# Hybrid decoder layer: joint first transfers, products of ones, another order around x block 4 and in the last FFN tile

**Trace summary.** The page is one execution under the profiler, slowest core; times in us unless marked ns, Lnnn a source line. Parts: engine busy times, 40 slices in busy tenths (PEclk is TensorE's granted clock), DMA queues, the critical chain, the costliest instruction groups (busy, mean ns, idle before and its releaser), DMA issues.

```text
span 297.6 us, 5277 instructions; the slowest of 8 cores (292.9 to 297.6 us)
## 1 busy us (share of the span) xinstructions
PE 280.5 (94%) x1894; PEld 247.7 (83%) x1894; DVE 228.3 (77%) x469; ACT 150.3 (51%) x349; POOL 2.8 (1%) x8
## 2 busy tenths in 40 slices
PE   5399999898999999999999998999999999999993
PEld 1388888687798877888889998999999999999992
DVE  1488798999685979997798587887687677668474
ACT  4343514765765697846453344645353635454440
POOL 1000000000000000000000000000000000000001
PEclk9999999999999999999999999999999999999999
DMA  5999999999989981989989999999999999999202
GB/s 112 293 315 334 301 336 324 327 324 313 313 250 285 311 304 49 264 241 282 344 300 268 301 330 336 325 349 322 296 326 333 332 320 337 303 325 330 86 1 70
DMA packets 24219, 83.42 MB, mean 280 GB/s; under 512 B 2817, under 2 KB 3841, under 8 KB 24194
## 3 DMA queue, kind: packets, MB, share of 16 engines
q1 hardware_dynamic: 24194, 83.10, 88.3%
HBM read 82.56 MB, written 0.52 MB: 279 GB/s over the span
## 4 chain that ended last, share of the span: by engine, by line
PE 63%; DMA 16%; DVE 8%; ACT 5%; SPq 5%; issue 3%; DVEq 0%; ACTq 0%
PE ps L1203 27%; PE ps L1184 10%; PE ps L1443 9%; DMA x_raw<-xb 6%; DMA ring<-w 5%; DMA w_key<-w 5%; SPq L471 3%; PE ps L1212 3%; PE ps L1214 3%; PE ps L1213 3%; DVE ring L776 2%; PE ps L1290 2%; PE ps L1453 1%; PE ps L1273 1%; ACT x_hi L534 1%
## 5 line engine op out<-in xcount | busy, mean ns | idle before, releaser
L1203 PEld LDWEIGHTS ps<-h,ring 128*128 128x128 f32 x672 | 78.6, 190 | 1.6
L1203 PE MATMUL ps<-h,ring 128*128 128x132 f32 x672 | 78.9, 276 | 0.0
L776 DVE SCALAR_TENSOR_TENSOR ring<-ring,c_row 128x1024 f32<-128x1024 f32 x48 | 57.6, 1219 | 5.4 <-ACT c_row L511 3.2
L735 ACT ACTIVATE cgate<-ps,params 128x128 f32<-128x128 f32 x22 | 10.1, 458 | 53.5 <-PE ps L1203 49.6
L1124 DVE SCALAR_TENSOR_TENSOR cgate<-ps,params,cgate 128x128 f32<-128x128 f32 x44 | 15.4, 351 | 22.6 <-ACT cgate L735 21.8
L1146 DVE TENSOR_TENSOR wd_lo<-ring,wd_hi 128x1024 fp32r<-128x1024 f32 x22 | 27.0, 1226 | 5.0 <-ACT wd_hi L752 4.9
L752 ACT ACTIVATE wd_hi<-ring 128x1024 fp32r<-128x1024 f32 x22 | 23.0, 1046 | 0.0
L1443 PE MATMUL ps<-wd_hi,ff_hi 128*128 128x512 f32 x44 | 19.2, 436 | 0.5 <-ACT ff_hi L743 0.5
L1212 PE MATMUL ps<-wk_hi,xj_hi 128*128 128x512 f32 x32 | 13.6, 424 | 5.8 <-DVE wk_lo L794 5.8
L1443 PE MATMUL ps<-wd_hi,ff_lo 128*128 128x512 f32 x44 | 17.4, 395 | 0.0
L1443 PE MATMUL ps<-wd_lo,ff_hi 128*128 128x512 f32 x44 | 17.3, 392 | 0.0
(11 more groups left out here) (178 smaller groups left out, 573.8 us busy)
## 6 DMA issues: line engine op xcount, KB each, us to landing
ring<-w SPq DMA_DIRECT2D x124, 512.0 KB, 17.4
ring<-xr SPq DMA_DIRECT2D x5, 512.0 KB, 15.5
w_value<-w SPq DMA_DIRECT2D x4, 512.0 KB, 16.2
x_raw<-xb SPq DMA_DIRECT2D x4, 512.0 KB, 7.0
w_u<-w SPq DMA_DIRECT2D x4, 512.0 KB, 16.9
xj_raw<-xb SPq DMA_DIRECT2D x3, 512.0 KB, 17.1
w_key<-w SPq DMA_DIRECT2D x3, 512.0 KB, 18.8
rows<-xr SPq DMA_DIRECT2D x3, 512.0 KB, 9.7
```

What stands on the lines that cost most here:

```text
L735: a_.activation(runs(dst[f % 2][:, :]), own_rows(src), ACT.Identity, scale=c_("conv_w", 2 * 2 * FT + j, 2 * 2 * FT + j + 1), bias=c_("conv ...
L776: v_.scalar_tensor_tensor(out=src, in0=src, scalar=1.0, in1=c_row[:, :], op0=ALU.mult, op1=ALU.mult, accum_out=mod_sum[:, n:n + 1]).then_i ...
L1203: mm = t_.matmul(dst, raw(chunk, k), moving(k), start=(k == 0), stop=(k == KT - 1))
```

**Timings so far.**

- median of 3 runs: 298.12 us (298.01 to 298.48)
- profiled execution: 299.42 us, span of its slowest core (7) 297.6 us
- spans of the cores: 297.1, 295.8, 292.9, 296.4, 295.8, 297.1, 296.2, 297.6 us
- TensorE products, weight loads: 94%, 83% of the span
- VectorE, ScalarE, GpSimd: 77%, 51%, 1%
- DMA, mean: 280 GB/s, 83.42 MB
- chain that ended last: TensorE 63%, DMA 16%, VectorE 8%, ScalarE 5%, SyncE's issues 5%

**Reference program.**

```python
mod = silu(c) @ ada_w + ada_b            # six vectors: shift1, scale1, gate1, shift2, scale2, gate2
h = rmsnorm(x, norm1_g) * (1 + scale1) + shift1
u, q, k, v = split(h @ w_in)             # 512 columns each
y_pool = pool_mixer(u)                   # trailing means over 2, 4, 8, 16 rows, then a 128x128 map
o = rmsnorm(stick_breaking_attention(rmsnorm(q), rmsnorm(k), v))   # 8 heads of 64, strictly causal
x = x + gate1 * (concat(y_pool, o) @ w_out)
h2 = rmsnorm(x, norm2_g) * (1 + scale2) + shift2
gate, val = split(causal_conv3(h2 @ w_up))    # 2816 columns each
x = x + gate2 * ((silu(gate) * val) @ w_down)
```

**Change tried.** Four edits.

1. First transfers. x piece n and key piece n (n = 0, 1) are laid side by side on the host in a new array `xk` and come as one 128 x 1024 transfer into a buffer that lies where `k_rows` 0 to 3 are later (`LONE` = 2 pieces). ScalarE's and VectorE's x split reads from there. The first key evacuation waits until the two shift products that read those weights are done. The head tensor is loaded by ScalarE, ahead of its first table load.
2. The first modulation sum is made in two halves of 512 columns, each after its half of c; the first half's sum is added to the constant column before the second.
3. After the spreading of c, TensorE makes four products of a matrix of ones with 256 columns of ones, into a bank that is overwritten later.
4. ScalarE evacuates key blocks 0 and 1 before it converts x block 4, and 2 and 3 after it. In the last FFN tile the split of the down weight comes first on both engines; `s_down` is counted so that the same products are waited for. At the end VectorE gates all four quarters and then adds the residual of 2 and 3, GpSimd that of 0 and 1.

```diff
 def weight_stream():
-    s = [("ada", 0), ("xj", 0), ("wk", 0), ("ada", 1), ("xj", 1), ("wk", 1), ("wv", 0)]
+    s = [("ada", 0), ("wk", 0), ("ada", 1), ("wk", 1), ("wv", 0)]
...
+        ring += [at(f"x_and_key{n}", [P, CH], F32, k_at + 4 * CH * n) for n in range(LONE)]
...
         def joint_cols(n):
             ks = slice(PIECES[n][0], PIECES[n][-1] + 1)
-            return flat(xj_raw[:, ks, :]), flat(xj_hi[:, ks, :]), flat(xj_lo[:, ks, :])
+            src = raw(("wk", n))[:, 0:HALF] if n < LONE else flat(xj_raw[:, ks, :])
+            return src, flat(xj_hi[:, ks, :]), flat(xj_lo[:, ks, :])
...
             sp.dma_start(c_line[0:1, :], crow).then_inc(s_cb, 16)
-            sp.dma_start(head_sb[:, :], cb).then_inc(s_head, 16)
...
+                elif chunk[0] == "wk" and chunk[1] < LONE:
+                    src = xk[chunk[1]]
...
             pool.wait_ge(s_xrows, 2)
-            for j in (0, 2):
+            for j in range(2):
                 pool.wait_ge(s_fin, j + 1)
                 residual(g_, j).then_inc(s_rows[j], 1)
...
+            act.dma_start(head_sb[:, :], cb).then_inc(s_head, 16)
             act.preload_act_table_set("silu_and_others")
...
             def joint_high(n):
-                act.wait_ge(s_xj[n], 16)
+                act.wait_ge(*(arrived(("wk", n)) if n < LONE else (s_xj[n], 16)))
...
             def key_raw(b):
                 act.wait_ge(s_k, b + 1)
+                if b == 0:
+                    act.wait_ge(s_shk, LONE)
...
             own_squares()
+            key_raw(0)
+            key_raw(1)
             x_high(4)
-            for b in range(JOINT):
-                key_raw(b)
+            key_raw(2)
+            key_raw(3)
...
             for f in range(FT):
+                if f == FT - 1:
+                    wd_high(f)
                 conv_base(f, 0, up_ps(f, 0), cgate, s_gate)
                 if f:
                     ff_high(f - 1)
+                if f < FT - 1:
+                    wd_high(f)
...
-            dve.wait_ge(s_crow, 2)
-            scale_of(0)
+            dve.wait_ge(*arrived(("ada", 0)))
+            for h in range(2):
+                dve.wait_ge(s_crow, h + 1)
+                src = raw(("ada", 0))[:, HALF * h:HALF * h + HALF]
+                into = sum_half[:, :] if h == 0 else mod_sum[:, 0:1]
+                ins = v_.scalar_tensor_tensor(out=src, in0=src, scalar=1.0, in1=c_row[:, HALF * h:HALF * h + HALF],
+                                              op0=ALU.mult, op1=ALU.mult, accum_out=into)
+                if h == 0:
+                    chained(ins)
+                    chained(v_.tensor_scalar(modc[:, 0:1], sum_half[:, :], modc[:, 0:1], None, ALU.add))
+                else:
+                    ins.then_inc(s_adasum, 1)
+            gain_of(0)
...
             for f in range(FT):
+                if f == FT - 1:
+                    wd_low(f)
                 taps(f, 0, cgate)
                 if f:
                     ff_low(f - 1)
+                if f < FT - 1:
+                    wd_low(f)
...
-                dve.wait_ge(s_down, (FT - 1, FT + 1)[h])
+                dve.wait_ge(s_down, (FT - 1, FT)[h])
...
-            gated(0)
-            gated(1)
-            dve.wait_ge(s_fin, 2)
-            residual(v_, 1).then_inc(s_rows[1], 1)
-            gated(2)
-            gated(3)
-            dve.wait_ge(s_fin, 4)
-            residual(v_, 3).then_inc(s_rows[3], 1)
+            for j in range(QUARTERS):
+                gated(j)
+            for j in (2, 3):
+                dve.wait_ge(s_fin, j + 1)
+                residual(v_, j).then_inc(s_rows[j], 1)
...
+            def ones_squared(times, n):
+                for _ in range(times):
+                    t_.matmul(ps[:, VP, 0:P * n], ones[:, :], bc(ones[:, :], [P, n, P], 1), start=True, stop=True)
+
...
+            ones_squared(4, 2)
...
-                    if h or f == FT - 1:
+                    if f == FT - 1 or (h and f < FT - DOWN_LAG):
                         mm.then_inc(s_down, 1)
```

More of the change, by code:

```diff
@@ L135 @@
 ROWS_IN = ("x", "xj", "xr")
-W_ROWS = [c for c in STREAM if c[0] not in ROWS_IN and c != ("wk", 1)]
-W_ROW = {**{c: n for n, c in enumerate(W_ROWS)}, ("wk", 1): W_ROWS.index(("wk", 0))}
+W_ROWS = [c for c in STREAM if c[0] not in ROWS_IN and c not in (("wk", 0), ("wk", 1))]
+W_ROW = {c: n for n, c in enumerate(W_ROWS)}
 OWN_SLOT = {("xr", 5): 1, ("xr", 6): 0, ("xr", 7): 1, ("out", 0): 0, ("out", 1): 1}
@@ L142, with hybrid_layer @@
 KEY_HOMES = 8
-def hybrid_layer(nc, w, cb, crow, xb, xr, xo, first, par, tab, tab2, pw, out):
+def hybrid_layer(nc, w, cb, crow, xk, xb, xr, xo, first, par, tab, tab2, pw, out):
     with ExitStack() as ctx:
@@ L172, in hybrid_layer @@
         modc = new("modc", [P, 6 * KT])
+        sum_half = new("sum_half", [P, 1])
         gain = new("gain", [P, 2 * KT])
@@ L227, in hybrid_layer @@
         v_first = at("v_first", [P, HALF], F32, z_at + HEADS * HQ * 4 * 13)
-        ring += [at(f"w_key{n}", [P, HALF * len(ks)], F32, z_at + 4 * HALF * ks[0]) for n, ks in enumerate(PIECES)]
+        ring += [at(f"x_and_key{n}", [P, CH], F32, k_at + 4 * CH * n) for n in range(LONE)]
+        ring += [at(f"w_key{n}", [P, CH], F32, z_at + 4 * CH * (n - 1)) for n in range(LONE, len(PIECES))]
         ring += [at(f"w_value{j}", [P, CH], F32, z_at + 4 * CH * (KT // 2 + j)) for j in range(KT // 2)]
@@ L280, in hybrid_layer @@
         s_ownnorm, s_hown = sem("own_x_normed"), sem("h_own_ready")
-        s_xj, s_xin = [sem(f"joint_x_in{n}") for n in range(len(PIECES))], {b: sem(f"x_in{b}") for b in range(JOINT, NB)}
+        s_xj, s_xin = {n: sem(f"joint_x_in{n}") for n in range(LONE, len(PIECES))}, {b: sem(f"x_in{b}") for b in range(JOINT, NB)}
         s_xhi, s_xlo = sem("x_hi_ready"), sem("x_split")
@@ L743, in ff_high, with wd_high @@
                 a_.activation(ff_hi[f % (DOWN_LAG + 1)][:, :], ff[f % 2][:, :], ACT.Identity).then_inc(s_ffhi, 1)
[L745 to L748, removed]
+            def wd_high(f):
                 act.wait_ge(*arrived(("down", f)))
@@ L752, in _ @@
                 a_.activation(wd_hi[f % (DOWN_LAG + 1)][:, :], raw(("down", f)), ACT.Identity).then_inc(s_wdhi, 1)
+            for f in range(FT):
+                if f == FT - 1:
+                    wd_high(f)
+                conv_base(f, 0, up_ps(f, 0), cgate, s_gate)
+                if f:
+                    ff_high(f - 1)
+                if f < FT - 1:
+                    wd_high(f)
                 act.wait_ge(s_conv, 2 * f + 1)
@@ L1138, in ff_low, with wd_low @@
                                  ALU.subtract).then_inc(s_fflo, 1)
[L1140 to L1143, removed]
+            def wd_low(f):
                 dve.wait_ge(s_wdhi, f + 1)
@@ L1147, in _ @@
                                  ALU.subtract).then_inc(s_wdlo, 1)
+            for f in range(FT):
+                if f == FT - 1:
+                    wd_low(f)
+                taps(f, 0, cgate)
+                if f:
+                    ff_low(f - 1)
+                if f < FT - 1:
+                    wd_low(f)
                 if f in SUMS_IN_FFN:
@@ L1432, in up, with down @@
                 mm.then_inc(s_gate if half == 0 else s_val, 1)
-            def down(f, halves=range(2)):
+            def down(f, pieces=((0, 512), (512, 1024))):
                 pe.wait_ge(s_wdlo, f + 1)
@@ L1437, in down @@
                 parts = ((ff_hi, wd_hi), (ff_hi, wd_lo), (ff_lo, wd_hi))
-                for h in halves:
+                for lo, end in pieces:
+                    h = lo // 512
                     for j, (a, b) in enumerate(parts):
@@ L1461, in _ @@
                     down(f - DOWN_LAG)
-            for h in range(2):
+            for piece in ((0, 512), (512, 1024)):
                 for f in range(FT - DOWN_LAG, FT):
-                    down(f, (h,))
+                    down(f, (piece,))
 def tiles(a, k):
@@ L1507, in lay_out, with core_arrays @@
     first = np.eye(P, dtype=np.float32)
-    return w, head, crow, first, par, tab, pw
-def core_arrays(n, xT, par, tab):
+    return w, first_keys, head, crow, first, par, tab, pw
+def core_arrays(n, xT, first_keys, par, tab):
     last_a = n // 2
@@ L1518, in core_arrays @@
     joint = tiles(np.concatenate([xT[:, P * b:P * b + P] for b in block_of[:JOINT]], 1), KT)
-    xb = np.stack([joint[:, 2 * j:2 * j + 2, :].reshape(P, CH) for j in range(KT // 2)] +
+    xk = np.stack([np.concatenate([joint[:, k, :], first_keys[:, k, :]], 1) for k in range(LONE)])
+    xb = np.stack([joint[:, 2 * j:2 * j + 2, :].reshape(P, CH) for j in range(1, KT // 2)] +
                   [tiles(xT[:, P * b:P * b + P], KT).reshape(P, CH) for b in block_of[JOINT:NB]])
@@ L1552 @@
     from concourse.bass_utils import run_bass_kernel_spmd
-    w, cb, crow, first, par, tab, pw = lay_out(inputs)
+    w, first_keys, cb, crow, first, par, tab, pw = lay_out(inputs)
     xT = np.ascontiguousarray(np.asarray(inputs["x"])[0].T)
```

25 lines of the change are left out of this document (11 added, 14 removed).

**Effect.** About level: a run takes 0.42% less time than it did.

| | before | after |
|---|---|---|
| median of 13 executions each, run side by side | 298.48 us | 297.72 us |
| ratio, with its 95% interval | | 0.9958 (0.9941 to 0.9976) |
| profiled execution | 299.42 us | 297.72 us |
| span of its slowest core | 297.6 us (core 7) | 295.9 us (core 5) |
| spans of the cores | 292.9 to 297.6 us | 292.5 to 295.9 us |

The ratio of 0.9958 is 1.25 us of 298.48; the forecast was 1.06 us. Four of the 13 executions of the new kernel and none of those of before took 313 to 319 us, with two cores at a granted clock of 0.90; they stand in the median but not in the ratio, which is why the two medians are only 0.76 us apart.

The account below looks back on a forecast made before the run. The prediction took the DMA stream's position at some 73 us as the bound; 0.41 us from the stream's start plus 0.65 us from the tail made 1.06 us off 298.12, so 297.1 us, range 296.2 to 298.4.

Parts of the forecast that it names:

- What bounds the kernel: Up to 85 us: the DMA stream's position at some 73 us sets the end; later delays pass on one for one.
- The head's issue, 0.41 us: Start: ScalarE issuing the head tensor lets the first weight issue at 1.14 instead of 1.55 us, 0.41 us off the end.
- The joint pieces, nothing: Start: saved issues worth nothing, longer rows under 0.1 us; first product 0.15 to 0.25 us later, without effect on the end.
- fast start: Rival, first transfers: whole rows shorten the slow memory phase by 0.8 us more, giving 296.3 us; chance 0.10.
- Second key set near 16.8 us: Key products at the start: the second set waits for its remainder, so starts near 16.8 instead of 17.10 us, 0.3 us earlier.
- Sum in halves, ones, order around x block 4, nothing: Before the scores: each gains nothing at the end, although the order removes a 1.17 us TensorE stall.
- The query weight's wait stays and grows: TensorE at 73.05 us: its 1.43 us wait remains and grows, while the weight lands some 0.4 us earlier.
- The tail, 0.65 us: After the last gate base: earlier split starts the taps 0.48 us sooner; with gates before residuals, the last store 0.65 us sooner.
- Tail only: Rival: the slow memory phase at 4 to 8 us begins no earlier, only 0.65 us gained, 297.5 us; chance 0.15.
- Stream only: Rival, last residuals: each takes 0.72 to 0.80 us even alone, so only 0.41 us gained, 297.7 us; chance 0.10.
- The relief of 1.43 us: Rival, query weight: it was late for its issue, so TensorE's 1.43 us wait goes, giving 296.0 us; chance 0.05.
- Slower: Rival, first transfers: larger pieces in new arrays stretch the slow start, stream 1.9 us later, 298.9 us; chance 0.12.

Follow-up runs that it names:

- the other order of the stream: Changed kernel with the last query weight ahead of x row block 2, two pool weights ahead of block 3, ScalarE/VectorE steps moved to match: ratio 0.9916 to before.
- start only: Changed kernel with the old last tile and old order of gates and residuals: ratio 0.9985 to the kernel before, mean span 294.49 us.
- more bytes: Changed kernel plus one unused 512 KB transfer ahead of modulation weight 4, awaited before the first shift product: ratio 1.0004 to before, mean span 295.51 us.

**Why the prediction held, and which of its steps did not.**

**What bounds the kernel: held.** A delay at 85 us is passed on one for one: the stretch behind it is 99.15 to 99.18 us long in both kernels, the extra transfer costs 1.79 us for 1.65 us of bytes, and the other order of the stream, with TensorE's waits gone, gives 1.22 us. The passing on has a limit: with the scores at 80 us, 0.5 us of the lead is given back.

**The head's issue, 0.41 us: held in the mean of the cores** (0.45). The ratio of that kernel alone (0.9984 to 1.0014) can't tell it from nothing, and whether the gain is the issue itself or the head's rows that left the queue with it is open.

**The joint pieces, nothing: failed.** The step that failed is a term of the sum that was put at nothing: the saved issues were called worth nothing, and the whole rows stood only in the upper bound of 1.2 us and in the rival fast start. The runs show 0.38 us off the mean span for the pieces alone, and 236 to 259 instead of 178 to 208 GB/s from 4 to 8 us at much the same busy share. With the head's 0.41 that makes some 0.8 us, about half way from the forecast of 0.41 to the bound of 1.2. With it went "0.15 to 0.25 us later" for the first product: it is 0.6 us earlier on the mean of the cores, and in the changed kernel only core 5, the slowest, is behind the 12.05 that was worked out (12.58). The Trainium skill, page "DMA: Bandwidth & Descriptors", section "Why small descriptors are slow (HBM only)", had led to an estimate of under 0.1 us for the longer rows; the measured 0.38 us in the span and 0.8 us by 12 us are several times that, so that overhead alone does not account for the gain. What accounts for it stays open: fewer and longer rows, fewer issues of SyncE, and another place of the data in memory changed together. A lack of issued work is unlikely: SyncE has issued 1.8 MB of the kernel before by 3.9 us, and its core 7 has moved only 0.93 MB by 8 us (116 GB/s).

**A sign of being wrong that did appear:** the prediction named scores that start earlier by much more than 0.4 us. They start 1.08 us earlier on the slowest core, and 1.09 us on the mean of the eight. Part of it is the joint pieces; the start edits give 0.76 us over many executions, and the rest is no more than two single ones differ by anyway.

**Second key set near 16.8 us:** 17.11 us on core 5, its x piece at 15.03 for 14.3 worked out, and earlier on all other cores, where that piece is taken between 10.97 and 12.41 us. It has no effect on the end, as said.

**Sum in halves, ones, order around x block 4, nothing: held** for the ones (-0.05) and the order (+0.11 with an error of 0.10); the halves stand inside the start edits, which together give 0.76 us for 0.83 of head and joint pieces. Ones and halves were not taken out of the changed kernel, so that either gives something only beside the joint pieces is not excluded by a run of its own. The granted clock that falls on some cores after the ones was not foreseen; its cost is too small to show in -0.05 us with an error of 0.10. "The first product sets run at 0.23 us a product" held on half the cores: the length of the first product is 0.50 us on cores 0, 3, 5 and 6 and 0.79 to 0.80 on the others, and on core 5 the products became slower within the first set (0.63 us long from 14.16 on).

**The query weight's wait stays and grows: held, by the mean of the cores.** TensorE's wait for the last query weight is 0.5 us before, 0.3 to 0.6 in the seven kernels with one part of the change, and 0.8 to 1.1 in the two traces of the change, in start only and with more bytes. All waits for DMA from 62 to 90 us are 1.1 us before and 1.7 and 1.2 after. The two slowest cores alone (1.43 and 1.20) would say the opposite.

**The tail, 0.65 us: mis-sized by little.** The split first: 0.48 expected, 0.49 in the rows and 0.40 in the mean span. The gates: 0.17 expected, 0.31 in the rows, 0.33 in the mean span. The term that was too small is the 0.1 us for the third gate; it is 0.23. One VectorE residual alone takes 0.75 / 2 = 0.38 us, the value taken. The 0.80 and 0.72 us for one beside GpSimd were for the most part waits. The Trainium skill, page "SBUF — State Buffer", section "Who interferes with whom", has it that a VectorE instruction with two SBUF inputs contends with GpSimd's reads. The trace agrees: the gates, which read one of their inputs from PSUM, stay at 0.38 us beside a busy GpSimd, the residuals do not.

**The rivals.** Tail only is refuted by the mean span of start only (-0.76 us with an error of 0.16) and by more bytes, though by its ratio each start part alone looked like it. Stream only falls with the 0.38 us residuals. The relief of 1.43 us did not come with the change; 1.22 us came when the order of the stream was changed. Slower did not occur: the longer first pieces made the slow phase shorter. Fast start is right in kind and half in size. The forecast of 1.06 us lacks the joint pieces' 0.38 and half of the gates' 0.33. In the mean span the change gives 1.50 us; the ratio's interval, 0.7 to 1.8 us, holds both numbers and can't tell them apart. That the forecast of 1.06 lies so near the 1.25 of the ratio is therefore in part luck: two of its terms were too small by 0.5 us together, and the scatter of the slowest core covers that.

**What to carry to other kernels.**

Where a saturated weight stream sets the end, an issue ahead of it and bytes early in it count in full (0.45 us for 0.41, 1.79 for 1.65), and the largest gain of this study, 1.22 us, came from putting the one transfer that the bottleneck engine waits for ahead of those that can wait. Look at the rate of the first ten microseconds on all cores: 167 GB/s at a busy share of 0.97 looked like a fixed cost of the memory, and was not. For a part of some tenths of a microsecond in a kernel of several cores, compare the mean span of the cores as well as the time of the slowest: its standard error is about half as large here (0.04 to 0.15 us against 0.11 to 0.29).

**What was unexpected of the hardware.**

- At the start 0.98 busy DMA engines moved 244 GB/s with rows of 4 KB, where 0.97 busy ones moved 167 with rows of 2 KB between (4 to 8 us, core 7, joint pieces alone and before); from 66 to 73 us, 0.98 to 0.99 means 313 to 317 GB/s (kernels after and before).
- After the products of ones and an idle time of 2.66 us TensorE's first real products on core 5 ran at the level of 2.4 GHz (0.23 us for 512 columns), from 14.16 us to the end of the set at 1.2 GHz (0.43 us), though the engine had been busy all the time between, and at 2.4 GHz again from 17.57 us. The granted clock of these stretches is 1.00 up to 13.8 us, 0.50 from 14.16 to 16.7 and 1.00 from 17.57. The first set of the kernel before runs at 0.43 us a product too, from 11.92 to 17.10 us, and its row shows a granted clock of 1.00, so that column alone does not tell the level.
- A few products of ones at the start change how often the granted clock falls later: a mean of 0.994 or lower on 49 of 488 core spans with them, on 8 of 1288 without.
